# A hybrid attention and gated-recurrence layer on eight cores: tokens loaded first, scan scores turned query-major, attention scores in quadrants of the array

## The chip, the cores and the metric

The kernel runs on 8 cores of one Trainium2 chip (two dies of four cores). Every core runs the same program on its own 64 of the 512 latent tokens. The metric is the device time of the slowest core in microseconds. TensorE is called PE here, VectorE DVE, ScalarE ACT, GpSimd POOL, and SyncE SP, which issues the transfers from memory.

## The reference

One layer, `DEPTH = 1`. Latent tokens `x` (512 x 1024) and context tokens `ctx` (256 x 1024) are RMS-normalised and modulated by a projection of the condition `c`. One input projection then feeds two branches, and their outputs are gated, merged and projected.

```python
mod = jax.nn.silu(c) @ w_mod[l] + b_mod[l]
shift, scale, gate = jnp.split(mod[:, None, :], 3, axis=-1)
h = _rms(x, norm_gain[l]) * (1.0 + scale) + shift
hc = _rms(ctx, norm_gain[l]) * (1.0 + scale_c) + shift_c
# A) differential attention, 8 heads, two maps of 64 dimensions each, QK-norm, rotary on latent tokens
s = jnp.einsum("bhmqd,bhmkd->bhmqk", qblk, k).astype(jnp.float32)
p = jax.nn.softmax(s, axis=-1)
w = p[:, :, 0] - lam * p[:, :, 1]
o_a = jnp.einsum("bhqk,bhkd->bhqd", w.astype(v.dtype), v)
# B) gated recurrence (HGRN2), 8 heads, 128 x 128 state, a forward and a backward scan with own forget gates
#    S_t = diag(f_t) S_{t-1} + (1 - f_t) outer v_t,  o_t = S_t^T q_t;  context first, then latent; directions summed
# merge
ya = (_rms(o_attn, subln_g) * (1.0 - lam_init)) * jax.nn.silu(h @ W_attn_z)
yh = _rms(o_hgrn, hgrn_g) * jax.nn.silu(h @ W_hgrn_z)
y = (g_a * (ya @ w_ba) + g_h * (yh @ w_bh)) @ w_o      # g_a, g_h: sigmoid gates of h
```

The result is `x + gate * y` for the latent tokens.

## The kernel before

**Layout.** A core owns 64 tokens (`TOK`). The other tokens of its half of the sequence are `NEAR` (192), the other half `FAR` (256), the context `TC` (256); all tokens `T` are 768 = 6 blocks of 128 (`TILES`). Products that need about full single precision are made as three products of split operands in a one-pass format (`mm3`: high x high, high x low, low x high, L484 to L486). ScalarE makes the high part (`split_hi`), VectorE the low part (`split_lo`). Plain float32 products take more passes. `token_major` (L491) runs the core's own projections with a stationary of 64 columns (the own tokens) in two column halves of the array, each with its own moving columns; `value_block` (L807) does so for the values.

**Order.** Nothing is scheduled by a planner at run time. `first_steps` writes one list `STEPS` of the gate and key stages, and each engine walks the same list and does its part. `UNITS` lists the weight blocks of 1 MB (gate blocks 0.5 MB) in the order in which SP loads them; `RAW` says into which buffer, and SP waits before a load until the buffer's last user is done. ScalarE's splits are tied to steps by `SPLIT_AFTER`.

**Front.** SP loads small tables, then a pair of token blocks ahead of each of the first three weight units. ScalarE sums squares, POOL makes the reciprocal root, ScalarE scales the even blocks and VectorE the odd ones (`x_scale`), PE transposes (`x_transposes`, L639), and the copies go to `xnT`: blocks 0 to 3 by VectorE, 4 and 5 by ScalarE. PE makes the modulation in eight products `MOD[0]` to `MOD[7]` (`mod_product`, L543) with a join each (`mod_join`, L559); each two joins release a `mod_finish` on VectorE, and that two calls of `modulate` on ScalarE (L991), `h_parts` on VectorE and a copy of the own tokens on POOL. Then PE takes `first_f` and `first_b`: the forward and backward gate logits of head 0, one block of 128 channels at a time as `h_parts` delivers them.

**Gate stage.** For each head: forward gate logits `f` (512 columns, `gate_f_logits`), backward ones `b` (768 columns), own projections between them (`products`), and `scan`. ScalarE applies the sigmoid (`gate_copy_f`, `gate_copy_b`); VectorE turns the gates into decayed keys `kf`, `kb` (two buffers for even and odd heads) and decayed queries `qdec` (`decays_f`, `decays_b`, `decayed_queries`, which increments `kp_ready`, L1402). `scan_scores(h)` (L628, L629) is token-major: for each of the 6 blocks, 128 decayed keys are stationary and the 64 decayed queries move, so that the result lies in `AT` as it is needed, after one copy (`at_copy`).

**Key stage.** Twelve key blocks; between them, `key_norm` on VectorE behind `key_rsqrt` on POOL, `key_transposes` (L704), and seven within-block stages (`intra`, L717): products of `mixK` and `mixQ` per head, which ScalarE (`mix`) and POOL (`levels_start`, `level_join`) prepare and VectorE picks into `AT` by mask.

**Sums and attention.** The tokens are turned back (`hk`, L760). Then for each head: `scores` (L778, L779), with the two maps' queries laid block-diagonally in `qbd` (128 x 128, half of it zeros), `token_sums` for the scan, and `weights_T` of the head before. VectorE takes the maximum, ScalarE the exponential, VectorE the coefficient (`lamv` holds 1 for the first map's 64 rows and minus lambda for the second's), ScalarE scales; after the transposes the two maps are added (`wT_side`, `wT_sum`). VectorE also sums the gate's weights (`gate_sums`) in between.

## Time and profile before

| | us |
|---|---|
| median of 3 runs (454.52 to 455.5) | 454.69 |
| the profiled execution, its own time | 454.47 |
| its span on the slowest core (core 1; the others 449.6 to 452.1) | 452.6 |
| PE busy | 421.9 (93%) |
| VectorE busy | 213.3 (47%) |
| ScalarE busy | 153.1 (34%) |
| POOL busy | 69.7 (15%) |
| memory read, mean | 168 GB/s |

Busy PE is the share of time in which it had at least one product under way. All times in the rows below are microseconds from the start of the span, except where ns is said; L484 is line 484 of the kernel. A number in brackets behind an instruction is the idle time of its engine just before it, and what ended it.

### The profile page before, as it was taken

To read this page: it belongs to the slowest core of one execution; us is meant where nothing else is said; L and a number is where in the kernel's file an instruction comes from. 1 tells how busy PE (TensorE), PEld (TensorE's weight loads), DVE (VectorE), ACT (ScalarE), POOL (GpSimd) and SP (SyncE) were. 2 spreads that over 40 slices of the span, in tenths; PEclk is the share of its full clock that TensorE was granted. 3 is DMA by queue.
4 is the path that set the end of the run, shared out by engine and by line. 5 is a ranking of instruction groups with operands and counts; after the bars stand their busy time and mean duration, and the time that the engine had idled before them with its cause. 6 is when DMAs were issued, how large, how long until landed. Compare 5 with 4: busy or idle time off the path is not lost.

```text
span 452.6 us, 7589 instructions; the slowest of 8 cores (449.6 to 452.6 us)
## 1 busy us (share of the span) xinstructions
PE 421.9 (93%) x2780; PEld 327.0 (72%) x2780; DVE 213.3 (47%) x432; ACT 153.1 (34%) x276; POOL 69.7 (15%) x89
## 2 busy tenths in 40 slices
PE   0774999999999999999999999998999999999997
PEld 0543688378787776778988988986877777787654
DVE  1426478527544777555367445337565841000022
ACT  3457252314221432122065243124664663110120
POOL 0102000000000010010338756133500000100010
PEclk9967799999999999999999999999999999999999
DMA  7999942796244350831705521022004048974494
GB/s 229 331 343 340 336 152 94 230 326 234 105 154 162 139 188 0 239 133 39 242 1 188 188 94 65 29 94 93 1 1 184 4 185 238 331 291 140 145 297 187
DMA packets 12739, 76.62 MB, mean 169 GB/s; under 512 B 1376, under 2 KB 1952, under 8 KB 5024
## 3 DMA queue, kind: packets, MB, share of 16 engines
q1 hardware_dynamic: 12704, 76.15, 49.7%
q8 instruction: 22, 0.36, 0.3%
q14 instruction: 13, 0.11, 0.1%
HBM read 75.88 MB, written 0.26 MB: 168 GB/s over the span
## 4 chain that ended last, share of the span: by engine, by line
PE 90%; DMA 5%; DVE 2%; issue 1%; ACT 1%; SPq 1%; POOL 0%; DVEq 0%; ACTq 0%; POOLq 0%
PE PS L484 19%; PE PS L485 18%; PE PS L486 18%; PE PS L491 14%; DMA wraw<-w_units 5%; PE PS L807 3%; PE PS L760 2%; PE PS L629 2%; PE PS L628 2%; PE PS L717 2%; PE PS L778 2%; PE PS L543 1%; PE PS L704 1%; PE PS L787 1%; PE PS L639 1%
## 5 line engine op out<-in xcount | busy, mean ns | idle before, releaser
L484 PE MATMUL PS<-hT,wgate 128*128 128x512 f32 (+1 forms) x192 | 71.1, 370 | 2.7 <-DVE wgate L1261 2.7
L485 PE MATMUL PS<-hT,wgate 128*128 128x512 f32 (+1 forms) x192 | 68.9, 359 | 0.0
L486 PE MATMUL PS<-hT,wgate 128*128 128x512 f32 (+1 forms) x192 | 68.7, 358 | 0.0
L484 PE MATMUL PS<-wkey,hT 128*128 128x256 f32 x192 | 55.4, 288 | 0.0
L486 PE MATMUL PS<-wkey,hT 128*128 128x256 f32 x192 | 54.3, 283 | 0.0
L485 PE MATMUL PS<-wkey,hT 128*128 128x256 f32 x192 | 54.3, 283 | 0.0
L484 PEld LDWEIGHTS PS<-hT,wgate 128*128 128x128 f32 x192 | 36.7, 191 | 12.8 <-issue 7.7
L485 PEld LDWEIGHTS PS<-hT,wgate 128*128 128x128 f32 x192 | 36.7, 191 | 5.5 <-issue 0.5
L486 PEld LDWEIGHTS PS<-hT,wgate 128*128 128x128 f32 x192 | 36.7, 191 | 5.5
L484 PEld LDWEIGHTS PS<-wkey,hT 128*128 128x128 f32 x192 | 36.8, 192 | 1.3 <-issue 0.8
L485 PEld LDWEIGHTS PS<-wkey,hT 128*128 128x128 f32 x192 | 36.8, 192 | 0.0
L486 PEld LDWEIGHTS PS<-wkey,hT 128*128 128x128 f32 x192 | 36.8, 192 | 0.0
L1428 DVE TENSOR_REDUCE ssn<-raw 128x8 f32<-128x512 f32 x12 | 8.2, 686 | 44.9 <-ACT raw L1102 44.9
L1101 ACT ACTIVATE raw<-PS 128x512 f32<-128x512 f32 x12 | 7.2, 598 | 58.8 <-PE PS L486 45.6
L491 PE MATMUL PS<-wraw,hown 128*64 128x512 f32 x104 | 24.9, 603 | 0.0
L1612 POOL TENSOR_TENSOR rrn<-rrn,mhalf 128x8 f32<-128x8 f32 x12 | 22.3, 1855 | 2.1 <-POOL rrn L1611 0.5
L1261 DVE TENSOR_TENSOR wgate<-wraw,wgate 128x1024 fp32r<-128x1024 f32 x11 | 13.5, 1227 | 17.7 <-ACT wgate L956 17.7
L543 PE MATMUL PS<-wraw,cond 128*32 128x256 f32 x48 | 5.0, 512 | 17.7 <-DMA wraw<-w_units 17.7
L491 PE MATMUL PS<-wraw_side,hown 128*64 128x512 f32 x88 | 20.9, 602 | 0.0
L484 PE MATMUL PS<-ATh,hk 128*128 128x512 f32 x48 | 20.4, 425 | 0.0
L484 PE MATMUL PS<-wTh,hk 128*128 128x512 f32 x48 | 19.6, 408 | 0.2 <-issue 0.2
L485 PE MATMUL PS<-ATl,hk 128*128 128x512 f32 x48 | 19.1, 398 | 0.0
(233 smaller groups left out, 777.7 us busy)
## 6 DMA issues: line engine op xcount, KB each, us to landing
wraw<-w_units SPq DMA_DIRECT2D x32, 1024.0 KB, 9.3
wraw_side<-w_units SPq DMA_DIRECT2D x14, 1024.0 KB, 10.3
wraw_summed<-w_units SPq DMA_DIRECT2D x4, 1024.0 KB, 14.8
wraw<-w_f SPq DMA_DIRECT2D x7, 512.0 KB, 7.4
xt<-tokens SPq DMA_DIRECT2D x3, 1024.0 KB, 12.9
wraw_more<-w_units SPq DMA_DIRECT2D x3, 1024.0 KB, 11.6
wraw<-w_b SPq DMA_DIRECT2D x4, 512.0 KB, 7.7
wraw_side<-w_b SPq DMA_DIRECT2D x4, 512.0 KB, 10.1
```

Of the source, the lines that this page charges most:

```text
L484: mm(dst, xh, yh, start=first, stop=False)
L485: mm(dst, xh, yl, start=False, stop=False)
L486: return mm(dst, xl, yh, start=False, stop=last)
L491: done = mm(dst[tile_rows(a), :], stationary, token_columns(raw, a), start=(k == first), stop=(k == last))
L543: last = mm(ps[3 + o % 2][strip, 0:UC], cond[:, k, :], wraw[RAW[n]][:, k, :], start=(k < STRIPS), stop=(k >= KB - STRIPS))
L628: mm(dst, kf[:, s, f_at[t]], qdec[:, s, 0, :], start=True, stop=False)
L629: last = mm(dst, kb[:, s, b_at[t]], qdec[:, s, 1, :], start=t not in f_at, stop=True)
L717: last = mm(ps[5][0:TOK, t], mixK[:, t], mixQ[:, t], start=True, stop=True)
L760: last = nc.tensor.transpose(two(b)[:, k * P:(k + 1) * P], src, ident)
L807: done = mm(dst[tile_rows(a), jj * P:(jj + 1) * P], sums[:, k, h * TOK:(h + 1) * TOK], quarter(n, kk)[:, h * P:(h + 1) * P], start=(k == 0 ...
L1261: v.tensor_tensor(s[:, 1, :, 0:w], raw_unit(n), s[:, 0, :, 0:w].bitcast(F32), ALU.subtract).then_inc(lo_ready, 1)
L1612: g.tensor_tensor(dst, dst, mhalf[:, 0:dst.shape[-1]], ALU.pow).then_inc(done, 1)
```

## The change

1. **Tokens first.** The first pair of token blocks is loaded ahead of everything, and each further pair one unit earlier. The gate weights f0 and b0 are loaded ahead of MOD[4] instead of MOD[6], and f1 ahead of MOD[6]. PE starts with the transposes; VectorE does all scaling and the copies of blocks 2, 3 and 4, ScalarE those of 0, 1 and 5. The order of products on PE is rewritten, with f1's blocks (into bank 6) mixed in with f0's and b0's.
2. **Scan scores query-major, two heads in column halves.** The 64 decayed queries of a head are now stationary and the decayed keys move; the even head takes one column half of the array and the odd one the other. The result is copied to `AQ`, transposed in six blocks, and copied to `AT`. Scores and transposes are steps of their own (`scan`, `at`), once for two heads.
3. **Attention scores in quadrants.** `qbd` becomes `qrope` without zeros. The two maps of two heads take the four 64 x 64 quadrants of the array; a head's two maps go to the two partition halves of one bank, for odd heads swapped (hence a second `lamv`).
4. **Within-block products in halves.** Even and odd heads write the two partition halves of bank 5.

Around these: a level's start on POOL waits for the last transposes, since `AQ` lies over `mixK`; banks of the turned tokens are rotated; the query turn uses bank 5.

```diff
-for _s, _ahead in ((("f", 0), MOD[6]), (("b", 0), MOD[6]), (("f", 2), ("q", 0)), (("b", 2), ("q", 2)), (("f", 3), ("q", 2)),
+for _s, _ahead in ((("f", 0), MOD[4]), (("b", 0), MOD[4]), (("f", 1), MOD[6]), (("f", 2), ("q", 0)), (("b", 2), ("q", 2)), (("f", 3), ("q", 2)),
...
     for h in range(2, HEADS):
         steps.append(("f", h))
         products(1)
-        if h == 2:
-            steps.append(("scan", 0))
+        if h % 2 == 0:
+            steps.append(("scan", h // 2 - 1))
         if h == 3:
             steps.append(("turn", "q"))
         steps.append(("b", h))
+        if h % 2 == 0:
+            steps.append(("at", h // 2 - 1))
         products(1)
-        steps.append(("scan", h - 1))
...
     for i in range(KBLOCKS):
         steps.append(("k", i))
-        if i == 1:
-            steps.append(("scan", HEADS - 1))
+        if i == 0:
+            steps.append(("scan", HEADS // 2 - 1))
+        elif i == 1:
+            steps.append(("at", HEADS // 2 - 1))
...
+            def scan_scores(p):
+
+                pe.wait_ge(kp_ready, 2 * p + 2)
+                if p > 0:
+                    pe.wait_ge(at_copied, p)
+                near, far, ctx_f, ctx_b = slice(0, NEAR), slice(0, NEAR + FAR), slice(NEAR, KF_N), slice(NEAR + FAR, KB_N)
+                for a in range(2):
+                    mm(ps[6][tile_rows(a), TOK:TL], qdec[:, a, 1, :], kb[:, a, far], start=True, stop=False)
+                for a in range(2):
+                    mm(ps[6][tile_rows(a), TOK:TOK + NEAR], qdec[:, a, 0, :], kf[:, a, near], start=False, stop=True)
+                for a in range(2):
+                    mm(ps[7][tile_rows(a), 0:TC], qdec[:, a, 0, :], kf[:, a, ctx_f], start=True, stop=False)
+                for a in range(2):
+                    last = mm(ps[7][tile_rows(a), 0:TC], qdec[:, a, 1, :], kb[:, a, ctx_b], start=False, stop=True)
+                last.then_inc(scan_ready, 1)
+
+            def scan_transposes(p):
+
+                pe.wait_ge(scan_copied, p + 1)
                 for t in range(TILES):
...
+                    bank, at = (ps[6], t) if t < TL // P else (ps[7], t - TL // P)
+                    last = nc.tensor.transpose(bank[:, at * P:(at + 1) * P], AQ[:, t * P:(t + 1) * P], ident)
                 last.then_inc(at_ready, 1)
...
-            pe.wait_ge(sc_ready, 1)
-            mod_product(MOD[0][1])
             x_transposes(0)
             x_transposes(1)
-            mod_product(MOD[1][1], 0, 4)
-            mod_join(MOD[0][1])
-            mod_product(MOD[1][1], 4, KB)
+            pe.wait_ge(sc_ready, 1)
+            mod_product(MOD[0][1])
             x_transposes(2)
             x_transposes(3)
...
+            mod_join(MOD[0][1])
+            mod_product(MOD[1][1])
+            x_transposes(4)
             mod_join(MOD[1][1])
...
             x_transposes(5)
...
+            mod_product(MOD[2][1])
+            mod_product(MOD[3][1], 0, 4)
+            mod_join(MOD[2][1])
+            mod_product(MOD[3][1], 4, KB)
+            mod_join(MOD[3][1])
+            first_f(0, 0, 1, 2)
+            mod_product(MOD[4][1])
+            first_b(0, 1)
+            mod_join(MOD[4][1])
+            first_b(2)
+            mod_product(MOD[5][1])
+            first_f(0, 3)
             mod_join(MOD[5][1])
...
+            first_b(3)
             mod_product(MOD[6][1])
...
+            first_f(1, 0, 1, 2, 3)
             mod_join(MOD[6][1])
             mod_product(MOD[7][1])
-            first_b(1)
+            first_f(0, 4)
             mod_join(MOD[7][1])
...
+            first_b(4)
+            first_f(0, 5)
+            first_b(5)
+            first_f(1, 4, 5)
+            first_f(0, 6)
             first_b(6)
-            first_f(7)
+            first_f(0, 7)
+            first_f(1, 6)
             first_b(7)
+            first_f(1, 7)
...
                 for h in range(HEADS):
                     t = slice(h * TOK, (h + 1) * TOK)
-                    last = mm(ps[5][0:TOK, t], mixK[:, t], mixQ[:, t], start=True, stop=True)
+                    at = slice(h // 2 * TOK, (h // 2 + 1) * TOK)
+                    last = mm(ps[5][tile_rows(h % 2), at], mixK[:, t], mixQ[:, t], start=True, stop=True)
...
             def scores(h):
-                b = 2 + 2 * (h % 2)
+
                 if h >= 2:
-                    pe.wait_ge(exp_ready, h - 1)
-                mm(ps[b], qbd[:, h, :], kT[:, h, 0:512], start=True, stop=True)
-                mm(ps[b + 1][:, 0:T - 512], qbd[:, h, :], kT[:, h, 512:T], start=True, stop=True).then_inc(s_ready, 1)
+                    pe.wait_ge(exp_ready, h)
+                for part, t in enumerate((slice(0, TL), slice(TL, T))):
+                    for a in range(2):
+                        for m in range(2):
+                            r = tile_rows(m)
+                            last = mm(PS[tile_rows(m ^ a), 2 + 2 * a + part, 0:t.stop - t.start], qrope[r, h + a, :],
+                                      kT[r, h + a, t], start=True, stop=True)
+                last.then_inc(s_ready, 2)
...
             for d in range(KB):
-                if d > 0:
+                if d > 0 and d % 2 == 0:
                     scores(d)
...
             squares(0)
-            x_scale(0)
             squares(1)
+            xT_copy(0)
+            xT_copy(1)
             prod_copy(*MOD[0])
-            x_scale(1)
             squares(2)
             prod_copy(*MOD[1])
-            x_scale(2)
+            xT_copy(5)
+            modulate(0)
             prod_copy(*MOD[2])
-            xT_copy(4)
-            xT_copy(5)
+            modulate(1)
             prod_copy(*MOD[3])
-            modulate(0)
-            modulate(1)
+            split_hi(split_index("f", 0))
+            modulate(2)
+            split_hi(split_index("b", 0))
+            modulate(3)
             prod_copy(*MOD[4])
-            modulate(2)
             prod_copy(*MOD[5])
-            modulate(3)
-            split_hi(split_index("f", 0))
             modulate(4)
-            split_hi(split_index("b", 0))
+            split_hi(split_index("f", 1))
             modulate(5)
...
                 pool.wait_ge(kp_ready, HEADS)
+                pool.wait_ge(at_ready, HEADS // 2)
                 link(g.tensor_tensor(mixK[:], gate_k[:, 0, :], gate_k[:, 1, :], ALU.add))
```

## Rows read from the trace of the kernel before

**Rows 1.** The page: PE's busy time, and its busy tenths in 40 slices of the span.
```profile
PE 421.9 (93%) x2780; PEld 327.0 (72%) x2780; DVE 213.3 (47%) x432; ACT 153.1 (34%) x276; POOL 69.7 (15%) x89
...
PE   0774999999999999999999999998999999999997
```

**Rows 2.** PE in order of time: start, us, line, operation, idle time before.
```profile
25.98 0.68 PE L543 MATMUL PS<-wraw,cond 128*32 128x256 f32 x8 [3.41 <-DMA wraw<-w_units]
...
44.36 0.77 PE L484 MATMUL PS<-hT,wgate 128*128 128x512 f32 x1 [2.71 <-DVE wgate L1261]
```

**Rows 3.** ScalarE in order of time, before 50 us.
```profile
22.41 1.06 ACT L975 ACTIVATE sqx<-xt 128x1024 f32<-128x1024 f32 x1 [2.08 <-DMA xt<-tokens]
...
34.84 0.80 ACT L991 ACTIVATE htmp<-xnT,modT 128x512 f32<-128x512 f32 x1
```

**Rows 4.** Stretches of the front: busy time by engine, PE clock, DMA share, GB/s.
```profile
core 1: us, PE busy (x) PEld busy (x) DVE busy (x) ACT busy (x) POOL busy (x), PEclk, DMA share, GB/s
...
26.50:33.00 6.50, 6.50 (x40) 4.61 (x36) 2.04 (x6) 2.92 (x4) 0.00 (x0) 0.50 0.99 340
...
40.40:50.20 9.80, 6.83 (x29) 4.34 (x29) 8.51 (x14) 5.51 (x8) 2.17 (x4) 0.50 1.01 328
```

**Rows 5.** Chain that ended last, where b1's products begin: start, us, what.
```profile
69.97 0.23 PE PS L484
```

**Rows 6.** The chain around one head's scan scores.
```profile
94.85 1.87 PE PS L491 x8
96.72 0.12 PE PS L628 x2
...
98.87 0.29 PE PS L484
```

**Rows 7.** The chain: four transposes and one within-block stage.
```profile
252.44 0.44 PE PS L704 x4
252.88 1.07 PE PS L717 x16
```

**Rows 8.** The chain: after b3, after b7, and the first key transposes.
```profile
127.64 1.87 PE PS L491 x8
...
209.38 1.87 PE PS L491 x8
...
235.30 0.63 PE PS L704 x4
```

**Rows 9.** VectorE: decayed queries of heads 3 and 7, the first key norm's end.
```profile
135.79 0.29 DVE L1402 TENSOR_TENSOR qdec<-qcum,hq 128x128 f32<-128x128 f32 x1 [0.17 <-DVE qcum L1397]
...
219.45 0.29 DVE L1402 TENSOR_TENSOR qdec<-qcum,hq 128x128 f32<-128x128 f32 x1 [0.17 <-DVE qcum L1397]
...
234.35 0.69 DVE L1456 TENSOR_TENSOR kn<-cosp,rotp 128x512 f32<-128x512 f32 x1
```

**Rows 10.** POOL: the levels' start, and the first key rsqrt.
```profile
219.89 1.29 POOL L1631 TENSOR_TENSOR mixK<-gate_k 128x512 f32<-128x512 f32 x1 [21.53 <-DVE qdec L1402]
221.40 2.54 POOL L1634 TENSOR_TENSOR gate_q<-hq,gate_f 128x512 f32<-128x512 f32 x2 [0.22 <-POOL mixK L1631]
229.41 0.20 POOL L1611 TENSOR_SCALAR rrn<-ssn 128x8 f32<-128x8 f32 x1 [5.47 <-DVE ssn L1428]
230.09 1.67 POOL L1612 TENSOR_TENSOR rrn<-rrn,mhalf 128x8 f32<-128x8 f32 x1 [0.47 <-POOL rrn L1611]
```

**Rows 11.** The chain: one head's attention scores; sixteen value products in halves.
```profile
361.49 0.86 PE PS L778 x2
362.35 0.43 PE PS L779 x2
...
373.77 1.90 PE PS L807 x32
```

**Rows 12.** ScalarE: the exponentials of two heads in turn.
```profile
359.18 0.90 ACT L1165 ACTIVATE E__121<-PS,nmax 128x768 f32<-128x768 f32 x1 [0.39 <-DVE nmax L1510]
...
364.53 0.90 ACT L1165 ACTIVATE E__121<-PS,nmax 128x768 f32<-128x768 f32 x1 [0.40 <-DVE nmax L1510]
```

**Rows 13.** VectorE: the wait for a gate weight unit.
```profile
349.23 0.35 DVE L1284 TENSOR_SCALAR gacc<-wraw,small 128x256 f32<-128x256 f32 x1 [2.90 <-DMA wraw<-w_units]
```

More of the change, by code:

```diff
@@ L157 @@
     if _unit in MOD:
-        RAW.append(MOD.index(_unit))
+        RAW.append(TOPS if _unit == MOD[7] else MOD.index(_unit))
     elif _unit in LATE:
@@ L529, in turn @@
                     at = slice(j * P, (j + 1) * P)
-                    last = nc.tensor.transpose(ps[7][:, at], src[:, at], ident)
+                    last = nc.tensor.transpose(ps[7 if what == "hq" else 5][:, at], src[:, at], ident)
                 last.then_inc(turned, 1)
@@ L1270, in _ @@
             v.memset(ones[:], 1.0)
-            v.memset(qbd[:], 0.0)
+            v.memset(AQ[:, 0:TOK], 0.0)
             link(v.memset(cond[:], 0.0))
-            v.memset(lamv[:], 1.0)
+            v.memset(lamv[0][:], 1.0)
+            v.memset(lamv[1][:], 1.0)
             dve.wait_ge(small_in, 16)
@@ L1495, in _ @@
                     dve.wait_ge(qcos_ready, 1)
-                    for m in range(2):
-                        r = slice(m * DH, (m + 1) * DH)
-                        last = v.tensor_tensor(qbd[r, :, m * TOK:(m + 1) * TOK], by_head(qsin[r, :]),
-                                               by_head(qcos[r, :]), ALU.add)
-                    last.then_inc(qbd_ready, 1)
+                    v.tensor_tensor(qrope[:], by_head(qsin[:]), by_head(qcos[:]), ALU.add).then_inc(qrope_ready, 1)
             key_norm(KBLOCKS - 1)
@@ L1738, in shape_constants @@
         rot[m + 16 if b < 16 else m - 16, m] = -1.0 if b < 16 else 1.0
-    return masks, np.eye(P, dtype=np.float32), pairs, rot
+    return np.concatenate([masks, masks]), np.eye(P, dtype=np.float32), pairs, rot
 def build_program():
```

182 lines of the change are left out of this document (89 added, 93 removed).

## The prediction

> **What bounds the kernel now.** I read the page's busy line and slices first. The tensor engine (PE) is busy 421.9 of 452.6 us, and full from the fifth slice to the end [rows 1]; what it does not do is nearly all in the first 50 us. So the end is set by two things: when PE gets an unbroken stream of work, and how long that stream is. The chain of waits ends on PE at almost every step, so a microsecond of PE work removed after 50 us is a microsecond of span, unless another engine's work then comes too late.
>
> Before 50 us, PE waits for weights, the last time at 25.98, and for the first split gate weight at 44.36 [rows 2]. The third pair of token blocks lands just before 22.41, and the first modulated block (`htmp`) is made at 34.84 [rows 3]. The windows show the DMA share at 0.99 to 1.01, so the arrival order is a fixed budget, and the clock at its lower level (1.2 GHz, shown as 0.50) from 26.5 to 33.0 and from 40.4 to 50.2 [rows 4]. PE had idled 3.4 us before the first fall [rows 2].
>
> **1. Tokens first.** A megabyte takes about 3.35 us: the third pair of token blocks lands at 22.35, the third weight unit behind it at 25.7 [rows 2, 3]. In the new order the third token pair lands at about 19.0, one unit earlier; the third weight unit stays at 25.7, and two 0.5 MB gate weights follow the fourth, at about 30 and 31.5, with the units of MOD[4], MOD[5] at 34.5 and 37.5. The hand-written orders then give:
> - squares of the third pair 19.1 to 21.5 (two of 1.06 us and their sums [rows 3]), rsqrt 1.1, scaling, transposes 4 and 5 and their copies (about 1 us each), so modulate(0) starts near 27.2 instead of 34.84.
> - gate weight f0 is split, with the second `mod_finish` ahead of it, by 34.0; first_f(0) starts at 34.1 instead of 44.36.
> - From there PE has f0, b0, f1 (5.5 + 8.3 + 5.5 us) and four mod units with joins (5.7): 25 us at full clock. I put PE at the lower clock until about 40 (+3 us), since it is busy for only part of 19 to 34, as it was ahead of 44.36, when it ran at that level for the first 6 us [rows 2, 4].
> - A new wait: f1's split is behind modulate(4), which needs the join of MOD[5] (PE, about 45.5). mod_finish 0.8, modulate 1.3, split_hi 1.05, then h_parts(4) and split_lo 1.2: ready at 50.5, while PE is out of work at 47.5. 3 us idle.
> - After that f1, M7, then blocks 6 and 7: end of f1 at 64.8. b1's split can only begin once f0 is finished and copied (62.4), 3.1 us, so b1 starts at 65.6.
> b1 starts at 69.97 in the old trace [rows 5]. **Gain 4.3 us.** Bounds: nothing (PE late in the same way at the lower clock) to 8 (no idle, full clock, only b1's split left).
>
> **2. Scan scores query-major.** Old: a head's ten products run from 96.72 to 98.87, 2.15 us, and 0.06 on the next matmul [rows 6]. That is about 0.22 us for each product with a 128-column stationary, twice what its 64 moving columns need in four passes. Eight heads: 8 x 2.21 = 17.7. New, per pair: two halves of 448 + 192 + 256 + 256 = 1152 columns. Four products of 512 columns in halves take 1.87 us [rows 6], i.e. 0.93 per 512 in both halves, so 1152 take 2.10. Six transposes at 0.11 (0.44 for four [rows 7]) are 0.66, and 0.15 for two changes of form: 2.9. Four pairs: 11.6. **Gain 6.1.** If the halves did not overlap, the columns would take 3.84 (four passes at 2.4 GHz, as 512 take 0.86 in [rows 11]), 4.65 with the rest, a loss of 0.9 in all; the row of the own products speaks against that, and I keep 4.5 to 6.5. The copies (704 columns, about 0.9 us) are on ScalarE under b's 8.3 us.
>
> Scores of a pair now need `kp_ready` of its second head. After b3 ends (127.64) it is there at 136.08, 8.44 later [rows 8, 9]; PE gets there after 1.87 + 5.5 + 1.87 = 9.2. Covered by 0.8 us. The last pair is not covered: b7 ends at 209.38 and the last `qdec` at 219.74, 10.36 later, since a 2048-column split is ahead of the decays [rows 8, 9]. PE has 1.87 of own product and one key block (5.8, from 213.44 to 224.97 for two) = 7.7. Before, two key blocks covered it. **New wait 2.8 us.**
>
> **3. Levels behind the transposes.** `AQ` lies over `mixK`, so POOL's levels_start now also waits for the last pair's transposes, and key_rsqrt(0) is queued behind it on POOL, key_norm(0) on VectorE behind that, key_transposes(0) on PE behind that. Counted from the end of b7: scores end 12.6, key block 1 18.4, transposes 19.1. levels_start takes 4.05 (219.89 to 223.94), the rsqrt 2.35 (until 231.76) [rows 10], key_norm 3.3 (until 235.04) [rows 9]: 28.9, PE at 29.1. PE has 1.87 and 5.95 to do: 27.0. Before, this was already just in time: the transposes followed at 235.30, 0.2 us late [rows 8]. **New wait 1.9.** The second key norm is then due at about 38 and ready at 35: the lag is worked off. Were there slack that I don't see, both waits would be 0; they cannot much exceed 4 each.
>
> **4. Within-block products in halves.** Eight products cost 1.07 us a stage, 0.134 each [rows 7]. Pairs could run together (0.107 per pair by the column rate, 0.6 us saved a stage), or be bound by loading the stationary, where 128-by-64 with 128 moving columns in halves takes 1.90 for 16, 0.119 each [rows 11]. That is the nearest row: 0.1 a stage, seven stages. **Gain 0.7**, bounds 0 and 4. The two masked copies of half the width, on VectorE, are under a key block.
>
> **5. Attention scores in quadrants.** Old: 0.86 + 0.43 = 1.29 per head [rows 11], 10.3 for eight. No row shows rows and columns of the array shared at once. If the four quadrants run together a pair costs 1.29: gain 5.2. If two at a time, nothing; if one after another, a loss of 10.3. The rows of halves are within 10% of full overlap, so I take full overlap. The stream becomes about 5.5 us per head instead of 6.1. ScalarE and VectorE pass one head to the next in 5.35 us when they run free (359.18 to 364.53 [rows 12]), and they are held up by a gate unit: 2.9 us at 349.23 [rows 13], which lands 6 us after the first two units are used, at best 1.2 us earlier than now. scores(6) now needs the exponentials of both heads before; I get exp(5) ready at 359.0 and PE there at 357.5. **Gain 5.2 - 1.5 = 3.7.**
> Here a rule speaks against it. The two quadrants of one head write one bank, in different partitions. The Trainium skill, TensorEngine Tiling (Array Packing), section Restrictions and Gotchas, says that different row tiles cannot access the same PSUM bank simultaneously; no row here tests it. By that rule, in program order, the second and third product could overlap and the others not; the sum by it is the fourth rival.
>
> **The sum.** 4.3 + 6.1 - 2.8 - 1.9 + 0.7 + 3.7 = 10.1. Against the profiled execution's 454.47 (span 452.6) that is 444.4, and against the median of 454.69 it is 444.6. I take 444.6. The memset of `qbd`, the second lambda column and the masks' 112 KB more are under the first weight arrivals. The tail is unchanged and its loads are released by PE's own progress.
>
> **Rivals.**
> - The clock falls again in the 3 us idle before f1, as it fell after 3.4 us before [rows 2, 4]: some 6.5 us of work at half speed, 3.3 us more: 447.9. Chance 0.2.
> - The waits of 2 and 3 are not there, or the idle before f1 is not: 4 us less, 440.6. For it: VectorE may be earlier. Against it: the order on VectorE and POOL is unchanged. Chance 0.15.
> - Quadrants overlap two at a time: the 3.7 go, 448.3. Chance 0.1.
> - The bank is shared in turn: three turns of 1.29 for a pair instead of two, 5.2 lost instead of 3.7 gained: 453.5. Chance 0.05.
> - Slower: the quadrants run one after another. A pair then costs 5.16 instead of 2.58, 10.3 lost: 444.6 + 3.7 + 10.3 = 458.6. It decides from about 4.1 us a pair on, since all else is worth 6.4. Chance 0.04.
> - Otherwise as forecast, 443 to 447, chance 0.46.
> The likeliest case's own range is 442 to 447; the range for 8 in 10 takes in the clock, the two-at-a-time quadrants and most of the missing waits: 440 to 450. What can be told from no change is 0.2%, 0.9 us. Faster 0.93, same 0.02, slower 0.05.
>
> **What would show it.** b1's first matmul near 65.6; the third pair's squares from 19 us. The scan's eight products of a pair in 2.1 us and the transposes in 0.66. PE idle of about 2.8 before the last scan scores, released by VectorE's `qdec`, and of 2 before the first key transposes. A pair's eight score products in 1.3 to 1.4 us; more than 4 makes the prediction wrong in sign. An idle of 1 to 2 us before the seventh head's scores, released by ScalarE's exponential. Clock at 0.50 beyond 50 us would give the first rival.

## The result, and the profile after

The changed kernel takes 454.0 us (median of 13 runs) against 455.03 us of the kernel before on the same chip: a ratio of 0.9967, with a 95% interval of 0.9954 to 0.998. The forecast was 444.6 with a range of 440 to 450. So the sign was right, the size was not: 1.5 us came instead of 10.1, and the range did not hold the time.

The page of the kernel after (core 4, the slowest, span 451.9 us), to be held against [rows 1]:

```profile
PE 412.0 (91%) x2740; PEld 312.4 (69%) x2740; DVE 215.3 (48%) x443; ACT 151.8 (34%) x278; POOL 70.6 (16%) x89
...
PE   0668699999999999999779999998999899999997
...
PEclk9986999999999999999997999999999999999999
```

The matmul engine has 9.9 us less to do, as a change that shortens its work should show. But its row now has a dent of two sevens in the middle where there was none, and the clock's row dips there too. The same engine in order of time, with the idle time and its releaser in brackets ([rows 2, 5, 8, 11] are the rows of before that these answer to):

```profile
35.93 0.76 PE L496 MATMUL PS<-hT,wgate 128*128 128x512 f32 x1 [2.31 <-DVE wgate L1299]
...
53.41 0.47 PE L496 MATMUL PS<-hT,wgate 128*128 128x512 f32 x1 [3.46 <-DVE wgate L1299]
...
71.06 0.47 PE L496 MATMUL PS<-hT,wgate 128*128 128x512 f32 x1 [0.86 <-DVE wgate L1299]
...
217.00 0.97 PE L634 MATMUL PS<-kb,qdec 128*64 128x448 f32 x4 [2.82 <-DVE qdec L1440]
...
235.91 1.08 PE L730 MATMUL PS<-small,kn 128*128 128x128 f32 x4 [2.33 <-DVE kn L1497]
...
361.22 1.52 PE L811 MATMUL PS<-kT,qrope 64*64 64x512 f32 x16 [1.24 <-ACTq L1205]
```

From top to bottom: f0 starts at 35.93 (forecast 34.1, [rows 2] 44.36), f1 at 53.41 after 3.46 us idle (forecast 50.5 after 3), and b1 at 71.06 (forecast 65.6, [rows 5] 69.97): the new front is no earlier at its end. The two waits of the scan's end are where they were forecast, 2.82 (2.8) and 2.33 (1.9), and so is the one on the exponential. Stretches of the same core around two of the idles (columns as in [rows 4]; PEclk is the granted clock, 0.50 being the lower level of 1.2 GHz):

```profile
core 4: us, PE busy (x) PEld busy (x) DVE busy (x) ACT busy (x) POOL busy (x), PEclk, DMA share, GB/s
...
50.00:52.00 2.00, 0.00 (x0) 0.00 (x0) 1.50 (x3) 2.00 (x4) 0.63 (x1) 1.00 1.03 348
52.00:58.00 6.00, 4.59 (x16) 3.75 (x16) 2.62 (x4) 0.70 (x2) 0.69 (x1) 0.73 0.99 336
...
232.00:236.00 4.00, 1.67 (x15) 1.50 (x14) 3.33 (x9) 1.08 (x2) 2.44 (x3) 0.96 0.00 0
236.00:242.00 6.00, 6.00 (x39) 5.55 (x40) 5.44 (x10) 2.03 (x5) 3.18 (x4) 0.50 0.49 172
```

The clock falls right behind an idle, where all the work is. Over all eight cores: it fell behind the idle of 3.46 us on 8, behind that of 2.8 us on 3, and behind that of 2.3 us on 8. In the kernel before it was full on every core from 60 to 445 us.

The parts themselves, in the chain of the same core ([rows 6, 7, 11]):

```profile
136.96 0.75 PE PS L634 x4
...
138.04 0.43 PE PS L638 x4
138.47 0.43 PE PS L640 x4
...
147.48 0.66 PE PS L648 x6
...
248.41 0.61 PE PS L744 x16
...
361.22 1.52 PE PS L811 x16
```

Scan scores of a pair take 1.94 us (136.96 to 138.90) and their transposes 0.66, against 2.15 per head before; a within-block stage 0.61 against 1.07; and a pair of attention scores 1.52 where two heads took 2.58. (From its own start to that of the next product a pair of attention scores takes 1.46; that measure is used where two kernels with the same neighbours are compared.)

So each part takes less time. To see where that went, I took the first start of one source line on each core, as in this view of the attention scores of core 4 (median and extremes of one instruction in ns, then the first and last start):

```profile
L811 PE MATMUL PS<-kT,qrope x64: 376/482/640, 325.6 to 362.4; 64*64 64x512 f32 x32, 64*64 64x256 f32 x32
```

With the turn of the hidden queries, the first within-block product, the first attention scores and the end of the span this gives four stages, here as means over the eight cores in us. The turn is the first transpose of the hidden queries (L530 before, L542 after). The last row belongs to an experiment told below.

| | start to turn | turn to within-block | to first scores | to the end | sum |
|---|---|---|---|---|---|
| before | 87.0 | 147.2 | 89.3 | 127.4 | 450.9 |
| after | 89.5 | 147.3 | 87.7 | 125.0 | 449.5 |
| forecast change | -4.3 | -1.4 | -0.7 | -3.7 | -10.1 |
| measured change | +2.5 | +0.2 | -1.6 | -2.4 | -1.3 |
| three reorderings (below) | 84.2 | 141.0 | 86.2 | 124.7 | 436.1 |

### The profile page after: what moved, and what is told of

It is laid out like the page before. It is cut to its first block, busy times and chain, and to the rows that moved or that the text cites. A ratio compares the mean times of both kernels' runs of the same rounds, so it can differ in the third digit from the quotient of the medians.

```text
span 451.9 us, 7525 instructions; the slowest of 8 cores (447.0 to 451.9 us)
## 1 busy us (share of the span) xinstructions
PE 412.0 (91%) x2740; PEld 312.4 (69%) x2740; DVE 215.3 (48%) x443; ACT 151.8 (34%) x278; POOL 70.6 (16%) x89
## 4 chain that ended last, share of the span: by engine, by line
PE 78%; DVE 6%; DMA 5%; issue 4%; ACT 4%; POOL 2%; SPq 0%; DVEq 0%; ACTq 0%; POOLq 0%
PE PS L496 18%; PE PS L497 16%; PE PS L498 16%; PE PS L503 13%; DMA xt<-tokens 4%; PE PS L842 3%; PE PS L789 2%; DMA wraw<-w_units 2%; PE PS L730 1%; PE PS L744 1%; PE PS L821 1%; DVE wgate L1299 1%; PE PS L555 1%; PE PS L657 1%; PE PS L634 1%
## 5 line engine op out<-in xcount | busy, mean ns | idle before, releaser
L496 PE MATMUL PS<-wkey,hT 128*128 128x256 f32 x192 | 56.5, 294 | 0.0
L497 PE MATMUL PS<-wkey,hT 128*128 128x256 f32 x192 | 55.2, 288 | 0.0
L498 PE MATMUL PS<-wkey,hT 128*128 128x256 f32 x192 | 55.1, 287 | 0.0
L496 PEld LDWEIGHTS PS<-wkey,hT 128*128 128x128 f32 x192 | 37.7, 196 | 2.5 <-issue 2.0
L497 PEld LDWEIGHTS PS<-wkey,hT 128*128 128x128 f32 x192 | 37.8, 197 | 0.0
L498 PEld LDWEIGHTS PS<-wkey,hT 128*128 128x128 f32 x192 | 37.7, 197 | 0.0
L657 PE MATMUL PS<-small,xt 128*128 128x128 f32 x48 | 9.1, 362 | 14.9 <-DVE xt L1349 14.9
L1299 DVE TENSOR_TENSOR wgate<-wraw,wgate 128x1024 fp32r<-128x1024 f32 x11 | 13.5, 1223 | 14.9 <-ACT wgate L989 14.7
## 6 DMA issues: line engine op xcount, KB each, us to landing
wraw_more<-w_units SPq DMA_DIRECT2D x3, 1024.0 KB, 13.5
```

Source lines behind the costliest of these rows:

```text
L496: mm(dst, xh, yh, start=first, stop=False)
L497: mm(dst, xh, yl, start=False, stop=False)
L498: return mm(dst, xl, yh, start=False, stop=last)
L657: last = nc.tensor.transpose(two(b)[:, k * P:(k + 1) * P], xt[:, t, k * P:(k + 1) * P], ident)
L1299: v.tensor_tensor(s[:, 1, :, 0:w], raw_unit(n), s[:, 0, :, 0:w].bitcast(F32), ALU.subtract).then_inc(lo_ready, 1)
```

## The experiments

The theory to test: each part saves what it should, and three idles of the matmul engine take it back, each at its own length and some once more through the lower clock. The rivals: the parts do not add up; the front is what it was; the clock costs nothing by itself. All ratios are to the kernel before, taken on the same chip. The first four runs shared one chip; so did the next three with the version that has all four reorderings; and so did the remaining four. What a run gains over the changed kernel is taken from the ratios, 0.996 being that of the changed kernel.

### The changed kernel again

> The changed kernel again, as the measure for the three runs beside it. Both theories expect its ratio to the kernel before at 0.995 to 0.998 (some 453 to 454 us), with the idle of about 3.5 us of the matmul engine ahead of the first products of head 1's forward decay gate, the granted clock at its lower level for 3 to 4 us right behind it, and the waits of 2.8 us (query halves) and 2.3 us (rotated keys).

453.38 us, 0.996 (0.9944 to 0.9976), with the same idles; the clock fell behind the 2.8 us on 4 cores. The mean turn was at 88.8 here and 89.5 in the first profile: two executions of one front differ by 0.7 us. Three more runs below have this front too, at 89.2, 89.6 and 89.8.

### The old front under the new rest

The token loads, transposes, modulation and first gates in the order of before:

```
-            mod_join(MOD[3][1])
-            first_f(0, 0, 1, 2)
-            mod_product(MOD[4][1])
-            first_b(0, 1)
...
+            for o in range(3, 6):
+                mod_product(MOD[o][1], 0, 4)
+                mod_join(MOD[o - 1][1])
+                mod_product(MOD[o][1], 4, KB)
             mod_join(MOD[5][1])
-            first_b(3)
+            first_f(0, 0, 1, 2)
             mod_product(MOD[6][1])
-            first_f(1, 0, 1, 2, 3)
+            first_f(0, 3)
+            first_b(0)
```

> Undoes the first part alone: the order of the front, from the token loads to the first decay gates, is that of the kernel before; scan scores, attention quadrants and within-block halves stay as changed. Theory (the new front gives nothing and loses): the turn of the first hidden queries comes at a mean over the cores of 87.0 us as before instead of 89.5, the lower clock at 52 to 58 us is gone, and the time falls by 2.5 to 3 us against the changed kernel, to 450.5 to 451.5 us (ratio 0.990 to 0.992). Rival (the front is worth its 4.3 us and the other parts do not add up): slower than the changed kernel, 455 to 458 us. Rival (what a front gives or takes is levelled out behind it, by the hidden products or the loads): no difference, 453.5 to 454.5 us.

452.1 us, 0.9928 (0.9903 to 0.9953): 1.3 us faster than the changed kernel. The first rival (a front worth 4.3) is out; the theory's 2.5 to 3 was twice too much. The mean turn came at 87.6 here, against 87.0 in the profile of before and 88.8 in the run beside it. The interval overlaps that of the changed kernel, so alone this run shows only that the new front gains nothing.

### The split of f1 earlier

```
             modulate(3)
+            split_hi(split_index("f", 1))
             prod_copy(*MOD[4])
             prod_copy(*MOD[5])
             modulate(4)
-            split_hi(split_index("f", 1))
...
             h_parts(3)
+            split_lo(split_index("f", 1))
             mod_finish(2)
             h_parts(4)
-            split_lo(split_index("f", 1))
```

> Changes two places of the new front: the high half of the split of head 1's forward gate unit is made on ScalarE ahead of the copies of two modulation products, and its low half on VectorE ahead of one finishing step of the modulation. Theory (the loss in the front is this one split, queued behind modulation work, and the low clock that its idle brings): the idle of 3.5 us falls under 1 us, the clock stays at full level after 50 us, head 1's backward gate starts 3 to 5 us earlier than at 71.0, and the time falls by 3 to 5 us against the changed kernel, to 449 to 451 us. Rival (the modulation is late by as much, and the idle only moves to the products that need hidden parts): an idle of 2 to 4 us further on, time within 1 us of the changed kernel.

449.27 us, 0.987 (0.9845 to 0.9896): 4.1 us faster than the changed kernel, as the theory had it. The matmul engine of core 0 in order of time; between these two rows no wait of it is left:

```profile
35.88 0.77 PE L496 MATMUL PS<-hT,wgate 128*128 128x512 f32 x1 [2.31 <-DVE wgate L1299]
65.62 0.47 PE L496 MATMUL PS<-hT,wgate 128*128 128x512 f32 x1 [0.86 <-DVE wgate L1299]
```

f0 starts as late as in the changed kernel, but b1 comes 29.7 us behind it instead of 35.1, and the clock is full on all cores from 50 to 70 us. One ScalarE instruction of 1.04 us and one VectorE instruction of 1.22 us, queued behind a modulation block that nobody waited for yet, held the front up. At the scan's wait of 2.8 us the clock now fell on 7 cores instead of 4, and the stretch from turn to within-block is 148.2 instead of 147.4.

### Filling that idle

```
             mod_product(MOD[6][1])
+            for _ in range(15):
+                mm(ps[5], split_buffer(split_index("f", 0))[:, 0, 0, 0:P], hT[:, 0, 0, 0:TL], start=True, stop=True)
             first_f(1, 0, 1, 2, 3)
```

> Adds 15 products of 128 by 512 whose results nobody uses (a free bank of PSUM), ahead of the first products of head 1's forward gate, where the matmul engine would be idle for 3.5 us; nothing else is changed. Theory (the clock falls because of that idle, and costs apart from it): the granted clock stays at full level through 52 to 58 us, and the time falls by 1.5 to 2 us against the changed kernel, to 452 us, though no useful work is moved. Rival (the clock falls because of what came before, or its fall is hidden under the waits for operands that follow): the clock falls all the same or the time is within 0.5 us of the changed kernel's. If the products take longer than the idle, they push the rest back by what is over, which the start of the first real product (53.4 us) shows.

452.65 us, 0.9948 (0.9927 to 0.9968), 0.7 us under the changed kernel on the same chip. In order of time on core 4, and its stretches:

```profile
49.90 3.69 PE L687 MATMUL PS<-hT,wgate 128*128 128x512 f32 x15
53.43 0.47 PE L496 MATMUL PS<-hT,wgate 128*128 128x512 f32 x1
...
69.49 0.47 PE L496 MATMUL PS<-hT,wgate 128*128 128x512 f32 x1 [0.86 <-DVE wgate L1301]
```

```profile
50.00:54.00 4.00, 4.00 (x18) 3.14 (x19) 3.38 (x5) 2.73 (x5) 1.30 (x2) 1.00 1.00 338
54.00:60.00 6.00, 6.00 (x43) 4.49 (x42) 1.26 (x5) 0.38 (x1) 0.00 (x0) 1.00 1.00 335
```

The real work starts when it did (53.43 and 53.41), the clock no longer falls, and b1 follows f1 after 16.06 us (53.43 to 69.49) instead of 17.65 (53.41 to 71.06 in the first profile after). These 1.6 us are the price of the lower clock in the front. The mean turn comes at 87.7 instead of 88.8. The end gained less, under the theory's 1.5, and the intervals of the two ratios overlap: here too the clock fell at the scan's wait on 7 cores instead of 4, and the stretch from turn to within-block is 148.2 instead of 147.4. One idle was cured and the next one cost more.

### The last head's decays ahead of the key unit's split

```
                 elif what == "b":
-                    next_lo("b", *at)
+                    if at[0] < HEADS - 1:
+                        next_lo("b", *at)
                     decays_b(*at)
                     if at[0] >= 2:
                         decayed_queries(*at)
+                    if at[0] == HEADS - 1:
+                        next_lo("b", *at)
```

> Changes one place: on VectorE the split of the last key unit (2.3 us, of which it also waits) is put behind the decays and decayed queries of the last head, for which the last pair's scan scores wait. Theory (the new waits cost their length, and more where the clock falls behind them): the wait of 2.8 us of the matmul engine on the query halves falls under 0.5 us, on those cores where the clock fell behind it that fall is gone, the key product after it still finds its unit split, and the time falls by 1.5 to 3 us against the changed kernel (453.5 in this comparison), to 450.5 to 452 us. Rival (the wait only moves: the key unit's low half comes later, and the key product or the rotated keys wait for it, as the idle ahead of the key transposes of 2.3 us grows to about 5): within 0.5 us of the changed kernel.

448.01 us, 0.9841 (0.982 to 0.9862): 5.4 us, more than the theory's 1.5 to 3. The wait went, and the one behind it stayed at its length (core 1):

```profile
214.75 0.97 PE L634 MATMUL PS<-kb,qdec 128*64 128x448 f32 x4
233.65 0.63 PE L730 MATMUL PS<-small,kn 128*128 128x128 f32 x4 [2.32 <-DVE kn L1497]
```

```profile
core 1: us, PE busy (x) PEld busy (x) DVE busy (x) ACT busy (x) POOL busy (x), PEclk, DMA share, GB/s
...
232.00:236.00 4.00, 2.35 (x30) 2.14 (x30) 3.90 (x6) 2.14 (x7) 0.42 (x1) 1.00 0.00 0
236.00:240.00 4.00, 4.00 (x36) 4.00 (x35) 3.44 (x9) 0.43 (x2) 3.43 (x4) 1.00 0.59 168
```

Behind the same idle of 2.3 us, where the clock had fallen on 8 cores of 8, it now fell on 1. That is the unforeseen part: turn to within-block is 143.5 (3.9 less, of which 2.8 are the wait) and within-block to scores 86.4 (1.4 less), although nothing in that stage was changed.

### The reciprocal root ahead of the levels

```
-                    if at[0] == 0:
-                        levels_start()
                     key_rsqrt(*at)
+                    if at[0] == 0:
+                        levels_start()
```

> Changes one place: on GpSimd the reciprocal root of the first keys' norms is made ahead of the mixing of the first levels instead of behind it. Theory: rrn is ready some 3 us earlier, the wait of 2.3 us ahead of the first key transposes is gone, and with it the granted clock's fall at 235 to 242 us (3 to 4 us at half speed, so 1.5 to 2 us more), together 2.5 to 4 us: 449.5 to 451 us. Rival (only the wait's own length): 1.8 to 2.3 us, 451.2 to 451.7 us. Rival (the levels, now later, are waited for by the within-block products, or VectorE itself is the late one): within 0.5 us of the changed kernel, with a wait of the matmul engine on mixed levels or on VectorE in its place.

449.56 us, 0.9873 (0.9851 to 0.9894): 4.0 us, as the theory had it with the clock and beyond the rival without. GpSimd and the matmul engine of core 4 ([rows 10] is the order of before, 229.41 for this root):

```profile
223.60 0.20 POOL L1653 TENSOR_SCALAR rrn<-ssn 128x8 f32<-128x8 f32 x1 [25.87 <-DVE ssn L1469]
223.94 1.67 POOL L1654 TENSOR_TENSOR rrn<-rrn,mhalf 128x8 f32<-128x8 f32 x1
228.54 1.28 POOL L1674 TENSOR_TENSOR mixK<-gate_k 128x512 f32<-128x512 f32 x1 [2.93 <-PE PS L648]
```

```profile
236.04 0.60 PE L730 MATMUL PS<-small,kn 128*128 128x128 f32 x4
```

The key transposes wait for nothing, and the matmul engine never waits for the later levels. Turn to within-block is 144.9 and within-block to scores 86.2. So this run and the one before it each won back the lower clock behind the idle of 2.3 us: 1.4 us and 1.6 us in the stage from within-block to scores.

### Gate sums unit by unit

```
-            gate_parts = {0: ((0, 1), 0, 3), 1: ((0, 1), 3, 6), 2: ((0, 1), 6, 8),
-                          3: ((2, 3), 0, 3), 4: ((2, 3), 3, 6), 5: ((2, 3), 6, 8)}
+            gate_parts = {0: [(0, 0, 6)], 1: [(0, 6, 8), (1, 0, 4)], 2: [(1, 4, 8)],
+                          3: [(2, 0, 6)], 4: [(2, 6, 8), (3, 0, 4)], 5: [(3, 4, 8)]}
```

> Changes the order of the gate sums of VectorE inside the attention loop: unit by unit instead of two units at a time, so that each unit's buffer comes free, and the last gate unit's load is issued, one to two heads earlier; the work is the same. Theory (on the slower cores the attention loop is held by that load: VectorE waits 4.28 us for it, and a head later the matmul engine 1.24 us for the exponential): both waits are gone, the stretch from the first scores to the first value product comes to 44.7 us on all cores as on the fast ones instead of up to 47.3, and the time of the slowest core falls by 1.5 to 2.5 us, to 451 to 452 us. Rival (the load is late because the DMA queues are full at that time, not because it is issued late): the wait shortens by less than 1 us and the time by less than 0.5 us. Rival (it is hidden behind the end of another core or of ScalarE): waits gone, time the same.

454.62 us, 0.9985 (0.9972 to 0.9998): no faster than the changed kernel. On no core does VectorE wait for the load in this loop any more (4.28 us on core 4 before), yet the waits for the exponential stayed, on every core and twice (core 4):

```profile
345.94 1.52 PE L811 MATMUL PS<-kT,qrope 64*64 64x512 f32 x16 [0.48 <-ACTq L1205]
...
358.67 1.52 PE L811 MATMUL PS<-kT,qrope 64*64 64x512 f32 x16 [1.24 <-ACTq L1205]
```

First scores to the end took 126.0 to 126.8 us on all eight, the length that only the slower half of the cores had before. So the theory's forecast failed: an earlier load in this order gains nothing. The cores of the changed kernel do speak for the load, though. There VectorE's wait for it and the time from the first to the last attention scores go together: 1.7 us and 34.5 on cores 1, 2 and 7, 3.2 and 35.8 on core 6, 4.3 and 36.9 on core 0, 4.5 and 37.1 on core 3. In the new order that wait is gone and the time is 36.5 to 36.6 us on every core, so another wait has taken its place. Which one is not shown; what VectorE has queued between two heads' maxima is the next candidate.

### All four together, and without the gate sums

> All four reorderings together on the changed kernel: head 1's forward gate split early, the last head's decays first, the reciprocal root first, gate sums unit by unit; the scan scores, quadrants and halves are those of the change. Theory (the losses are independent and add): 4.1 us for the split as measured, 1.5 to 3 for the decays, 2.5 to 4 for the root, 1 to 2.5 for the gates, together 9 to 13 us against the changed kernel: 441 to 444.5 us, with the granted clock at full level from 40 us to the end. Rival (they overlap: what one gives is waited away at the next, since loads and VectorE set the pace): 446 to 449 us.

> The changed kernel with three reorderings, without that of the gate sums: head 1's forward split early, the last head's decays ahead of the key unit's split, the reciprocal root ahead of the first levels. Theory (the gate sums' new order cost something, since with it all cores wait twice for 1.2 us on the exponential and take 36.6 us from the first to the last attention scores, where the fast cores of the changed kernel take 34.4): 439.5 to 440.5 us, 1 to 2 us under the run with all four (441.45), and the whole of it 13 to 14 us under the changed kernel. Rival (the order of the gate sums is worth nothing either way): 441.2 to 441.7 us.

With all four: 441.45 us, 0.9702 (0.9678 to 0.9725). Without the gate sums: 439.51 us, 0.9677 (0.9663 to 0.969), the fastest version, 14.9 us under the kernel before. The clock is full on all cores from 50 us until the span is all but over. From the first scores to the end the version with the gate sums takes 126.6 us and the one without 124.7, so that reordering costs 1.9 us on the mean core, as its theory had it; by the ratios, taken on two chips, it is 1.1 us, with intervals that overlap.

By the ratios the three alone gave 4.1, 5.4 and 4.0 us, together 13.5; in one kernel they give 12.9. The totals add, but in part by luck. The lower clock behind the idle of 2.3 us (1.4 to 1.6 us) is won back in two of the three single runs and can be won only once in one kernel, while the early split alone lost 0.8 us again at the scan's wait and in one kernel does not.

### The old front with the scan's end repaired

As the old front above, with the decays and the root moved.

> The front of the kernel before, everything behind it as changed, and the two reorderings at the scan's end and the first key transposes. With the run above it gives what the new front is worth once its split is early and no wait behind it costs anything. Theory: the new front is worth 2.6 to 2.9 us (the mean turn of the hidden queries at 84.4 against 87.0 us, and 449.3 against 452.1 us where the waits behind were left in), so 442.3 to 443.3 us here. What the prediction's first term says: 4.3 us, so 444 to 445 us here. Rival (the front does not matter once the rest is clean): within 0.5 us of the run above.

442.83 us, 0.9753 (0.9731 to 0.9775), 3.3 us over the version with the new front. So the new front is worth 2.8 us (452.1 against 449.27) to 3.3 us once its own idle is gone, and nothing with it. The forecast of 442.3 to 443.3 held.

### Products row half by row half

```
-                for part, t in enumerate((slice(0, TL), slice(TL, T))):
-                    for a in range(2):
-                        for m in range(2):
+                for m in range(2):
+                    for part, t in enumerate((slice(0, TL), slice(TL, T))):
+                        for a in range(2):
...
-                for h in range(HEADS):
+                for h in (*range(0, HEADS, 2), *range(1, HEADS, 2)):
```

> As three_orders, but the products of the within-block stage and of the attention scores are issued row half by row half: all products of the even heads (of the lower rows of the contraction) first, then those of the odd ones. Each product, its operands and its place in PSUM are the same, only the order is. Theory (the gain of these two parts is that products of the two halves run at the same time, which only neighbours in the queue can): the within-block stage takes 1.0 us instead of 0.61, seven times, and a pair of scores 2.2 to 2.5 us instead of 1.45, four times, together 5.5 to 7 us: 445.5 to 447 us. Rival (they are shorter because a half-size product is shorter by itself, or because both are hidden behind VectorE and ScalarE): within 1 us of three_orders.

441.4 us, 0.9717 (0.9704 to 0.9731): 1.9 us over the version with three reorderings, between the two forecasts. Core 0 of that version, then of this run:

```profile
225.94 0.69 PE L744 MATMUL PS<-mixQ,mixK 128*64 128x64 f32 x16
226.56 0.39 PE L496 MATMUL PS<-wkey,hT 128*128 128x256 f32 x1
...
334.12 1.52 PE L811 MATMUL PS<-kT,qrope 64*64 64x512 f32 x16
335.58 0.50 PE L496 MATMUL PS<-ATh,hk 128*128 128x512 f32 x1
```

```profile
225.45 0.97 PE L744 MATMUL PS<-mixQ,mixK 128*64 128x64 f32 x16
226.34 0.39 PE L496 MATMUL PS<-wkey,hT 128*128 128x256 f32 x1
...
335.57 1.53 PE L811 MATMUL PS<-kT,qrope 64*64 64x512 f32 x16
337.03 0.50 PE L496 MATMUL PS<-ATh,hk 128*128 128x512 f32 x1
```

The within-block products of the two halves differ in the column half alone. Their stage goes from 0.62 to 0.89 us from its start to the next product's; seven times 0.27 is the 1.9. For these the theory holds in the main: neighbours in different column halves run together. It had 1.0 us, not 0.89; some overlap is left where the even heads' products end and the odd heads' begin.

The attention scores take 1.46 either way. That theory's prediction for them failed. Two readings were left: the new order does not break the overlap, or a product in a quadrant is shorter by itself. The starts of single products decide. Here are those of the version with three reorderings from 334.1 to 334.2 us, then those of this run from 335.5 to 336.47 (each float32 product has two records, one for each half of its passes):

```profile
L811 PE MATMUL PS<-kT,qrope x4: 640/640/640, 334.1 to 334.1; 64*64 64x512 f32 x4
```

```profile
L811 PE MATMUL PS<-kT,qrope x8: 589/614/640, 335.6 to 336.1; 64*64 64x512 f32 x8
```

All four products of 512 columns start within 0.02 us in the one and within 0.04 us in the other. Their two records are 0.48 us apart, where those of a 128 by 128 product in the kernel before are 0.43 apart (core 1, 361.33 and 361.76), so a product in a quadrant is no shorter. In the program of this run the 256-column products of the first row half stand ahead of the 512-column ones of the second; by the records the engine starts these first. So the order in which the products are issued is not the order in which the quadrants start them, and the four still run together.

### All three idles filled

15, 22 and 18 products that nobody uses, ahead of f1, of the last scan scores and of the first key transposes:

```
+                    if at[0] == HEADS // 2 - 1:
+                        pe.wait_ge(at_copied, HEADS // 2 - 1)
+                        fill(22)
                     scan_scores(*at)
...
+                    if at[0] == 0:
+                        pe.wait_ge(at_copied, HEADS // 2)
+                        fill(18)
                     key_transposes(*at)
```

> The changed kernel with products whose results nobody uses in its three waits: 15 of 128 by 512 ahead of head 1's forward gate, 22 of 128 by 256 ahead of the last pair's scan scores, 18 of 128 by 256 ahead of the first key transposes. No wait is taken away and no useful work moved, so what it gains is what the lower clock behind the waits costs. Theory: the granted clock is at full level on all cores from 45 us to the end, and the time falls by 1.7 us for the front's, 1.7 us for the one at the keys, and up to 1.7 us for the one at the scan on the cores that had it: 448.5 to 450.5 us, against 453.4. Rival (the lower clock costs little, as operands are late anyway, and the reorderings gained by the waits' own lengths): 452 to 453.5 us. If the fillings are longer than the waits, they take back what is over, which the starts of the first real products show.

448.46 us, 0.9878 (0.986 to 0.9896): 3.7 us under the changed kernel by the ratios (5 by the medians, which were taken beside different runs of the kernel before), with no wait shortened. Counted from the turn, the last scan scores and the first key transposes of core 4 start 127.0 and 145.9 us later in both kernels (turn at 88.28 here, 90.03 in the first profile after), so the added products took back nothing either. Core 4 in order of time and in stretches:

```profile
212.75 2.32 PE L646 MATMUL PS<-hT 128*128 128x256 f32 x18
215.24 0.97 PE L634 MATMUL PS<-kb,qdec 128*64 128x448 f32 x4 [0.17 <-issue]
...
231.66 2.32 PE L646 MATMUL PS<-hT 128*128 128x256 f32 x18
234.14 0.63 PE L737 MATMUL PS<-small,kn 128*128 128x128 f32 x4 [0.17 <-issue]
```

```profile
234.00:242.00 8.00, 7.86 (x72) 7.12 (x74) 6.84 (x12) 2.51 (x7) 4.95 (x6) 1.00 0.64 210
```

## Why the prediction was wrong, step by step

The step that failed is the first term: the new front was put at a gain of 4.3 us and lost 1.3 to 2.5. Beside it the sum left out what the lower clock costs behind each of the three idles, although it had the idles themselves. By stages the forecast missed by 6.8 us in the front, 1.6 between turn and within-block, 1.3 at the end, and erred by 0.9 the other way in between.

- **What bounds the kernel** was read rightly: the span is a stream of matmul work from 50 us on, and each of the reorderings moved the end by about what it moved the stream.
- **Tokens first: forecast 4.3 us gained, measured 2.5 lost by the turns of the two profiles, and 1.3 by the times of the changed kernel and the one with the old front.** The idle before f1 was in the forecast at 3 us and came at 3.46. Two things were not. Behind it the clock fell on every core: filling it brought the turn from a mean of 89.2 over two executions to 87.7, so 1.5 us, and from f1 to b1 it is 1.6. This is the first rival (3.3 us, chance 0.2), true in kind and half as large. And the front's worth without the idle was put at 7.3 us where 2.8 to 3.3 were measured. Its 69.97 of [rows 5] was core 1, whose turn at 88.7 is 1.7 us later than the mean of its cores, so part of the gain was set against one core's late loads. Of the rest f0's start has 1.8 (35.88 on core 0 in the run with the early split, for the forecast 34.1). Where the last 0.5 to 1 us went is not shown. The bound "nothing" was written beside this term, and the truth lay beyond it.
- **Scan scores: forecast 6.1, measured 6.1.** With both waits removed the stretch from turn to within-block is 141.04 against 147.16. A pair was costed at 2.10 and 0.66, with 0.15 for two changes of form, 2.9 in all; from its start to the next product's it takes 2.04 and 0.75 (136.79 to 138.83 and 147.32 to 148.07 on core 4).
- **The two waits: forecast 2.8 and 1.9, measured 2.8 and 2.3**, for the reasons given: taking away the split ahead of the decays ended the one, and taking the levels off the root's way ended the other. What the forecast did not charge is the clock behind them: 0.9 us before the first within-block product (147.3 against 146.4 with the idles filled) and 1.5 behind it (87.7 against 86.2).
- **Within-block halves: forecast 0.7, measured 3.2** (0.46 us in each of seven stages; the stretch that holds them went from 89.3 to 86.2). The term was sized by the nearest row, the own products at 0.119 each, that is by loading; the products of two column halves do run together, which is the case that its upper bound of 4 stood for.
- **Quadrants: forecast 5.2 - 1.5, measured 3.7 on the quick cores and 1 to 2 on the others.** A pair takes 1.52 us in the chain instead of 2.58, so four save 4.2, not the 5.2 of full overlap. First scores to the end took 127.4 us before and 123.7 to 126.7 now, longest on the cores that have the wait of 1.24 on the exponential and the longest wait for the gate load. The time is that of the slowest core. The forecast had this wait at 1.5, and on the right instruction.
- **The fourth rival fell.** The two quadrants of one head write different partitions of one bank, and a pair would have taken 3.87 us in turns. The Trainium skill, TensorEngine Tiling (Array Packing), section Restrictions and Gotchas, says that different row tiles cannot access the same PSUM bank simultaneously; the trace has four products, two of either row half, start on two banks within 0.02 us, and 1.46 us for all eight, so here the measurement decides against it.

From the version with three reorderings to the changed kernel the mean span grows by 13.4 us. The lower clock has 3.9 of it (1.5 + 0.9 + 1.5, by the stages of the run with all idles filled), the idle before f1 3.4 (87.6 against 84.2), and the two waits at the scan's end 5.4 (146.4 against 141.0); 0.7 is left, as much as two executions of one front differ by. The forecast's four gains without its two waits at the scan's end, 4.3 + 6.1 + 0.7 + 3.7 = 14.8, are what the repaired version gained over the kernel before (14.9). That agreement is luck: a front and an end put too high and halves put too low cancel.

What stays open: why the clock fell on some cores and not on others behind the same idle, and what holds the attention loop when VectorE no longer waits for the gate load.

## What to carry to other kernels

When a change shortens the stream of the engine that sets the end, list every producer that had just been in time, and move its instruction forward in its own queue with the change: here three such moves were worth 12.9 us on top of a change that by itself gave 1.5. Price an idle of the matmul engine like these, of 2.3 to 3.5 us, at its length and one to two more for the clock, and look at the idles together, since curing one changed what the next cost. Take the start of a stage from all cores, not from the slowest alone.

## What the runs showed of the hardware

- The clock's fall does not go by the length of the idle alone. Behind the idle of 2.3 us it fell on 8 cores of 8 in five profiles in which an idle of 2.8 us lay 19 to 22 us ahead of it (on 7 of 8 in a sixth, that of the early split), and on 1 of 8 when that one was gone. Behind the idle of 2.8 us itself it fell on 2 to 7 cores of 8 in seven profiles.
- Matmuls of 64 rows by 64 columns in the four quadrants of the array overlap nearly fully: eight of them, four of 512 and four of 256 moving columns, took 1.46 us, where one 128 by 128 product of each size takes 0.86 + 0.43 [rows 11]. Products of different row halves wrote different partitions of one bank at the same time, and by the records of the run in row order a product starts ahead of one that stands before it in the program and waits for its own quadrant.
- Products whose results nobody uses, issued into an idle, kept the clock at its full level and saved 3.7 us net in the run with all three idles filled.
